# Rebuilding the router stretch between the mixer and the experts of a hybrid decoder layer, and widening the weight ring from fourteen to sixteen slots

## The edit

- The `h2` tokens are normed tile by tile; each of the four turns gets a bank of its own (two of `pt`, two of `pu`) and holds four blocks of one token tile, where it held two blocks of both tiles in the two banks of `pt`.
- For the logits the split tokens are stationary and the router's 64 columns move, so the result has tokens in the partitions; the turn back is left out, and one more reduce on VectorE adds the two parts.
- The chosen experts `m_sel` and the triangle `strict` are held as fp32r and so are the operands of the rank products.
- VectorE makes the ranks and `p_tr` first and the gates after them; `bank_read`, for which expert 0 waits, is signalled after the gates.
- TensorE gathers blocks 0 and 1 ahead of expert 0 and the other six in pairs ahead of its slabs 0, 1 and 2; the gates are turned after slab 3.
- The ring has 16 slots. The two new ones lie on the memory of `LN2`, `N2SQ` and what follows, and `ROUTE` and `WROUTER` move.

```diff
-SLOTS = 14
+SLOTS = 16
...
-ROUTE, WROUTER, BDOWN, BRAW = 5632, 6656, 9216, 10240
+ROUTE, WROUTER, BDOWN, BRAW = 6144, 5120, 9216, 10240
...
+        m_sel = over_mixer("m_sel", work_at, ROUTE, [P, NT, EXPERTS])
+        strict = over_mixer("strict", work_at, ROUTE + 512, [P, P])
...
+        h2_bank = [pt[:, 0, :], pt[:, 1, :], pu[:, 0, :], pu[:, 1, :]]
...
-        slots += [freed[:, RING * part + q, :, :] for q in LAST for part in range(2)] + [w(H2, 2048, 4)]
+        slots += [freed[:, RING * part + q, :, :] for q in LAST for part in range(2)] + [w(LN2, 2048, 4), w(LN2 + 2048, 2048, 4), w(H2, 2048, 4)]
...
+                elif at in (SLOTS - 3, SLOTS - 2):
+                    sp.wait_ge(h2_ready, NT)
+                    sp.wait_ge(small_split, 2)
...
-            pe.wait_ge(h2_ready, 2)
             h2 = w(H2, 2048, NT)
-            turns_of_tokens(TURNS["h2"], lambda t, k: h2[:, t, P * k:P * (k + 1)], 4)
-            pe.wait_ge(turn_lo, 12 + 2 * G)
+            for r in range(4):
+                t, q = divmod(r, 2)
+                if q == 0:
+                    pe.wait_ge(h2_ready, t + 1)
+                for m in range(4):
+                    mm = pe.transpose(h2_bank[r][:, P * m:P * (m + 1)], h2[:, t, P * (4 * q + m):P * (4 * q + m + 1)], ident[:, :])
+                mm.then_inc(turn_out, 1)
             pe.wait_ge(small_split, 2)
-            narrow_product(oT)
-            narrow_back(1)
+            for t in range(NT):
+                pe.wait_ge(turn_lo, 8 + 2 * G + 2 * (t + 1))
+                for part in range(2):
+                    for k in range(KD):
+                        mm = pe.matmul(pb[:, 384 + 2 * SH * t:384 + 2 * SH * (t + 1)], oT[part][:, k, P * t:P * (t + 1)], small[:, k, :],
+                                       start=part == 0 and k == 0, stop=part == 1 and k == KD - 1)
+            mm.then_inc(narrow_out, 1)
 
             pe.wait_ge(chosen, 1)
-            m_sel = w(ROUTE, 64, NT)
-            strict = w(ROUTE + 512, P)
-            pe.matmul(pb[:, 64:96], strict, m_sel[:, 0, :], start=True, stop=True)
-            pe.matmul(pb[:, 96:128], strict, m_sel[:, 1, :], start=True, stop=False)
-            pe.matmul(pb[:, 96:128], ones[:, :], m_sel[:, 0, :], start=False, stop=True)
+            every = ones[:, :].bitcast(F32R)
+            pe.matmul(pb[:, 64:96], strict[:, :], m_sel[:, 0, :], start=True, stop=True)
+            pe.matmul(pb[:, 96:128], strict[:, :], m_sel[:, 1, :], start=True, stop=False)
+            pe.matmul(pb[:, 96:128], every, m_sel[:, 0, :], start=False, stop=True)
             for t in range(NT):
-                mm = pe.matmul(pb[:, 128:160], ones[:, :], m_sel[:, t, :], start=t == 0, stop=t == NT - 1)
+                mm = pe.matmul(pb[:, 128:160], every, m_sel[:, t, :], start=t == 0, stop=t == NT - 1)
             mm.then_inc(rank_out, 1)
...
-                slab(0, xe)
-                slab(1, xe)
-                slab(2, xe)
-                slab(3, xe)
+                for s in range(4):
+                    if first:
+                        first_blocks(range(2 * s + 2, min(2 * s + 4, KD)))
+                        first_rows_in(2 * s)
+                        first_rows_in(2 * s + 1)
+                    slab(s, xe)
+                if first:
+                    turn_gates()
                 turn_one_hot()
...
             pe.wait_ge(p_ready, 1)
-            first_gather()
-            turn_gates()
+            first_blocks((0, 1))
...
-            dve.wait_ge(ln2_in, 16)
-            norm(resid, 16, w(LN2, D), w(H2, 2048, NT), h2_ready, 7)
+                if t == 0:
+                    dve.wait_ge(ln2_in, 16)
+                norm(resid, 16, w(LN2, D), w(H2, 2048, NT), h2_ready, 7, (t,))
...
-            link(dve.tensor_tensor(logit, pb[:, 384:448].rearrange("p (t e) -> p t e", t=NT),
+            link(dve.tensor_reduce(logit, pb[:, 384:512].rearrange("p (t q e) -> p t e q", t=NT, q=2), AX.X, ALU.add))
+            link(dve.tensor_tensor(logit, logit,
                                    br_row[:, :].rearrange("p (a e) -> p a e", a=1).broadcast_to([P, NT, EXPERTS]), ALU.add))
...
-            one_hots(0, 0, 0, 0).then_inc(p_ready, 1)
             dve.wait_ge(cleared, 1)
             bias_select(0, 0)
+            dve.wait_ge(rank_out, 1)
+            rk = w(ROUTE + 64, 64, NT)
+            link(dve.tensor_scalar(rk, pb[:, 64:128].rearrange("p (t e) -> p t e", t=NT), 1.0, None, ALU.add))
+            link(dve.tensor_tensor(rk, rk, m_sel[:, :, :], ALU.mult))
+            link(dve.tensor_scalar(slot[:, :, 0:EXPERTS], rk, -1.0, None, ALU.add))
+            dve.tensor_copy(count[:, :], pb[:, 128:160])
+            one_hots(0, 0, 0).then_inc(p_ready, 1)
+            dve.wait_ge(route_exp, 1)
+            link(dve.tensor_reduce(den[:, 0:2], ex, AX.X, ALU.add))
+            link(dve.reciprocal(den[:, 2:4], den[:, 0:2]))
+            link(dve.tensor_tensor(ex, ex, den[:, 2:4].rearrange("p (t a) -> p t a", a=1).broadcast_to([P, NT, TOPK]), ALU.mult))
+            link(dve.tensor_tensor(hot3, hot3, column(ex), ALU.mult))
+            link(dve.tensor_reduce(gate[:, :, 0:EXPERTS], by_e, AX.X, ALU.add))
+            gates_of(0, 0, 0)
+            dve.nop().then_inc(d_lo, 1)
+            dve.nop().then_inc(bank_read, 1)
```

More of the change, by code:

```diff
@@ L899, in gather, with first_blocks @@
                 return mm
-            def first_gather():
-                for c in range(KD):
+            def first_blocks(blocks):
+                for c in blocks:
                     if c >= 2:
@@ L905, in first_gather, with first_rows_in, turn_gates @@
                     gather(c, 0, (pb, pa)[c % 2][:, 0:T]).then_inc(first_out[c % 2], 1)
+            def first_rows_in(c):
+                pe.wait_ge(first_read[c % 2], c // 2 + 1)
+            def turn_gates():
                 for q in range(2):
                     pe.wait_ge(first_read[q], KD // 2)
+                pe.wait_ge(gates_split, 1)
+                for t in range(NT):
+                    mm = pe.transpose(pa[:, P * t:P * (t + 1)], gate4[:, t, :, :].rearrange("p a e -> p (a e)").bitcast(F32), ident[:, :])
+                mm.then_inc(weights_t, 1)
             def open_accumulators():
@@ L1013, in expert @@
                 slab(11, actT)
[L1015 to L1019, removed]
             pe.wait_ge(bias_split, 2)
@@ L1287, in _ @@
             for r in range(4):
-                turned(TURNS["h2"] + r, oT[0][:, 2 * r:2 * r + 2, :], 2)
+                t, q = divmod(r, 2)
+                act.wait_ge(turn_out, TURNS["h2"] + r + 1)
+                act.activation(oT[0][:, 4 * q:4 * q + 4, P * t:P * (t + 1)], h2_bank[r].rearrange("p (a b) -> p a b", a=4),
+                               ACT.Copy).then_inc(turn_hi, 1)
             for t in range(NT):
@@ L1291, in _ @@
                 act.activation(h2s[0][:, t, :], w(H2, 2048, NT)[:, t, :], ACT.Copy).then_inc(h2_hi, 1)
-            narrow_turned(2)
             act.wait_ge(route_exp_arg, 1)
@@ L1393, in turned_lo, with norm @@
                 dve.tensor_tensor(dst, pt[:, n % 2, :].rearrange("p (a b) -> p a b", a=2), hi_part, ALU.subtract).then_inc(turn_lo, 1)
-            def norm(src, st, weight, dst, ready, roots):
-                for t in range(NT):
+            def norm(src, st, weight, dst, ready, roots, tiles=range(NT)):
+                for t in tiles:
                     dve.wait_ge(root, roots + t)
@@ L1700, in _ @@
                 dve.tensor_tensor(v, pu[:, bank_of(n) + t, :], v, ALU.add).then_inc(x2_ready, 1)
-            dve.wait_ge(ln2_in, 16)
-            norm(resid, 16, w(LN2, D), w(H2, 2048, NT), h2_ready, 7)
+                if t == 0:
+                    dve.wait_ge(ln2_in, 16)
+                norm(resid, 16, w(LN2, D), w(H2, 2048, NT), h2_ready, 7, (t,))
             for r in range(4):
-                turned_lo(TURNS["h2"] + r, oT[1][:, 2 * r:2 * r + 2, :], oT[0][:, 2 * r:2 * r + 2, :])
+                t, q = divmod(r, 2)
+                dve.wait_ge(turn_hi, TURNS["h2"] + r + 1)
+                place = (slice(None), slice(4 * q, 4 * q + 4), slice(P * t, P * (t + 1)))
+                dve.tensor_tensor(oT[1][place], h2_bank[r].rearrange("p (a b) -> p a b", a=4), oT[0][place], ALU.subtract).then_inc(turn_lo, 1)
             for t in range(NT):
@@ L1711, in _ @@
             dve.memset(gate[:, :, :], 0.0)
-            link(dve.tensor_tensor(w(ROUTE + 512, P), upper[:, :], ident[:, :], ALU.subtract))
+            link(dve.tensor_tensor(strict[:, :], upper[:, :], ident[:, :], ALU.subtract))
             logit = w(ROUTE + 64, 64, NT)
@@ L1736, in _, with gates_of, one_hots @@
             by_e = hot.rearrange("p (t j e) -> p t e j", t=NT, j=TOPK)
[L1737 to L1757, removed]
+            with nc.allow_low_precision(reason="each sum is zero or one"):
+                dve.tensor_reduce(m_sel[:, :, :], by_e, AX.X, ALU.add).then_inc(chosen, 1)
+            def gates_of(i, g, buf):
                 four = bass.ds(i * TURNED + GROUP * g, GROUP)
```

(14 more changed lines are left out.)

## The computation

```python
x = x + jnp.matmul(mixed, w_out[layer])
h2 = rms_norm(x, ln2_w[layer]).reshape(b * l, d)
x = x + moe_ffn(h2, w_router[layer], b_router[layer], w_gate_up[layer], b_gate_up[layer],
                w_down[layer], b_down[layer]).reshape(b, l, d)

# in moe_ffn (256 tokens, d = 1024, 32 experts, TOP_K = 4)
logits = jnp.matmul(h, w_router).astype(jnp.float32) + b_router.astype(jnp.float32)
top_vals, top_idx = lax.top_k(logits, TOP_K)
gates = jax.nn.softmax(top_vals, axis=-1)
# the tokens of each expert are gathered; then for each expert e:
gu = jnp.matmul(xblk, w_gate_up[e]) + b_gate_up[e]
g = jnp.minimum(gu[:, 0::2], SWIGLU_LIMIT)
u = jnp.clip(gu[:, 1::2], -SWIGLU_LIMIT, SWIGLU_LIMIT)
act = (u + 1.0) * (g * jax.nn.sigmoid(SWIGLU_ALPHA * g))
return jnp.matmul(act, w_down[e]) + b_down[e]      # weighted by the gates and summed per token
```

## Baseline

| | |
|---|---|
| median of three runs | 1435.18 us |
| the profiled execution's own time | 1436.37 us |
| span in the profile | 1434.5 us |
| PE busy | 1302.0 us, 91% |
| DVE busy | 461.8 us, 32% |
| ACT busy | 347.2 us, 24% |
| HBM read | 468.12 MB |
| q1, the queue of the slabs | 464.02 MB, 83.2% of 16 engines |
| chain that ended last | DMA 49%, PE 44%, DVE 3% |

### One profiled run, no edit

How to read it: one execution, slowest core, us unless ns; L and a number is a source line. 1 busy time by engine, 2 the same in 40 slices (tenths; PEclk the granted TensorE clock), 3 DMA queues, 4 the chain that set the end, 5 groups by cost and what they waited for, 6 DMA issues and landing times.

```text
span 1434.5 us, 16275 instructions
## 1 busy us (share of the span) xinstructions
PE 1302.0 (91%) x6657; PEld 658.4 (46%) x6657; DVE 461.8 (32%) x832; ACT 347.2 (24%) x588; POOL 48.1 (3%) x74
## 2 busy tenths in 40 slices
PE   5999999999996999989889898988888988888986
PEld 4877799888775333323223233223233323232322
DVE  4757667776765111111111111111111111111111
ACT  4654476456532111111101111101111100111110
POOL 3000001021300000000000000000000000000000
PEclk9999999999997999999999999999999999999999
DMA  8453444434494999999999999999999999999996
GB/s 257 149 171 121 132 145 161 164 120 173 140 350 165 393 409 409 409 409 409 409 409 409 409 409 409 409 409 409 409 409 409 409 409 409 409 409 409 410 409 245
DMA packets 136609, 470.31 MB, mean 328 GB/s; under 512 B 7572, under 2 KB 7648, under 8 KB 136528
## 3 DMA queue, kind: packets, MB, share of 16 engines
q1 hardware_dynamic: 134736, 464.02, 83.2%
q0 software_dynamic: 1792, 5.18, 1.4%
HBM read 468.12 MB, written 1.05 MB: 327 GB/s over the span
## 4 chain that ended last, share of the span: by engine, by line
DMA 49%; PE 44%; DVE 3%; SPq 1%; ACT 1%; issue 1%; DVEq 0%; ACTq 0%
PE pu L587 16%; PE pt L942 14%; DMA freed<-in_w_gate_up 14%; DMA raw<-in_w_gate_up 8%; DMA work<-in_w_gate_up 7%; DMA freed<-in_w_down 5%; DMA beyond_rows<-in_w_gate_up 5%; PE pu L625 5%; DMA raw<-in_w_down 4%; DMA beyond_rows<-in_w_down 3%; DMA gate_s<-in_w_gate_up 3%; DMA work<-in_w_down 1%; SPq L457 1%; PE pb L897 1%; PE pt L651 1%
## 5 line engine op out<-in xcount | busy, mean ns | idle before, releaser
L942 PE MATMUL pt<-freed,xeT 128*64 128x512 f32 x848 | 203.5, 604 | 28.9 <-DMA freed<-in_w_gate_up 28.9
L1781 DVE TENSOR_SCALAR gm<-pt 128x256 f32<-128x256 f32 x64 | 27.2, 425 | 512.3 <-PE pt L942 512.3
L587 PE MATMUL pu<-w_hi,part_a 128*128 128x512 f32 x512 | 169.8, 404 | 7.3 <-DVE w_lo L1375 5.4
L942 PE MATMUL pt<-raw,xeT 128*64 128x512 f32 x600 | 144.3, 604 | 21.1 <-DMA raw<-in_w_gate_up 21.1
L1375 DVE TENSOR_TENSOR w_lo<-raw,w_hi 128x2048 fp32r<-128x2048 f32 x56 | 128.7, 2317 | 48.9 <-ACT w_hi L1055 48.9
L942 PEld LDWEIGHTS pt<-freed,xeT 128*64 128x64 f32 x848 | 52.2, 136 | 145.9 <-DMA freed<-in_w_gate_up 75.7
L1798 DVE SCALAR_TENSOR_TENSOR d_parts<-pt,g_row,d_parts 128x512 fp32r<-128x512 f32 x32 | 24.0, 751 | 280.9 <-ACT d_parts L1330 280.9
L942 PE MATMUL pt<-freed,actT 128*64 128x512 f32 x448 | 106.2, 602 | 8.0 <-DMA freed<-in_w_down 7.5
L587 PEld LDWEIGHTS pu<-w_hi,part_a 128*128 128x128 f32 x512 | 98.2, 192 | 31.7 <-issue 9.2
L1055 ACT ACTIVATE w_hi<-raw 128x2048 fp32r<-128x2048 f32 x56 | 105.6, 1906 | 24.3 <-PE pu L587 22.2
L587 PE MATMUL pu<-w_lo,part_a 128*128 128x512 f32 x256 | 101.4, 396 | 0.0
(11 more groups left out here) (286 smaller groups left out, 1467.4 us busy)
## 6 DMA issues: line engine op xcount, KB each, us to landing
freed<-in_w_gate_up SPq DMA_DIRECT2D x106, 1024.0 KB, 18.6
raw<-in_w_gate_up SPq DMA_DIRECT2D x75, 1024.0 KB, 18.6
freed<-in_w_down SPq DMA_DIRECT2D x56, 1024.0 KB, 18.6
raw<-in_w_in SPq DMA_DIRECT2D x40, 1024.0 KB, 5.1
beyond_rows<-in_w_gate_up SPq DMA_DIRECT2D x38, 1024.0 KB, 18.6
raw<-in_w_down SPq DMA_DIRECT2D x36, 1024.0 KB, 18.5
work<-in_w_gate_up SPq DMA_DIRECT2D x19, 1024.0 KB, 18.5
gate_s<-in_w_gate_up SPq DMA_DIRECT2D x18, 1024.0 KB, 18.7
```

The costliest lines, as they stand in the source:

```text
L587: last_mm = pe.matmul(dst, stat_parts[a], move_parts[b], start=first and q == 0, stop=last and q == 2)
L942: mm = pe.matmul(pt[ROWS * b:ROWS * (b + 1), bank, :], operand[:, k, :], in_rows[at][:, kk, N * b:N * (b + 1)], start=s == 8 and kk == 0, ...
L1781: dve.tensor_scalar(gm[:, :], gu[:, :, 0], LIMIT, None, ALU.min).then_inc(gm_ready, 1)
```

## Expected

The slabs, arriving at 409 GB/s, bound the expert stretch, so the stream's restart and the slabs fetched before it set the end. Sum: 5.1 + 2.8 + 1.9 = 9.8 us, so 1425.3 us; range 1421.5 to 1430.0.

## Measured

Faster: a run takes 0.91% less time than it did.

The changed kernel takes 1423.77 us (median of five runs, 1422.76 to 1424.13) against 1436.27 us for the kernel before in the same comparison. The ratio is 0.9909 with a 95% interval of 0.9892 to 0.9926: faster by 12.5 us, where the forecast was 9.8 us. The profiled span went from 1434.5 to 1421.9 us, by 12.6 us.

A forecast was written before the change was run, and what follows sets the result against it.

The forecast's parts named there:

- The bound: Expert stretch: slabs arriving at 409 GB/s bound the kernel; the end follows the stream's restart, less what was fetched before it.
- The slots: Slab ring: two more slots take two slabs from the stream after the restart, worth 5.1 us in full.
- Ready one-hot matrices: Router stretch: `p_tr` ready at about 451.3 us instead of 454.13, which is 2.8 us earlier.
- Ranks in one pass: Router's rank products: two passes took 2.36 us; in one pass each they take about 1.2 us.
- The spread gathers: Start of expert 0: two gathered blocks ahead instead of eight let the stream start 1.9 us earlier relative to `p_tr`.
- the price of a pair of blocks between the slabs: Expert 0: the other six gathered blocks delay slabs 0 to 2 by 1.7 us each.
- The fear for the other side: VectorE's gates and odd-block copies delay gathers and first slabs; restart over 10 us late, 1443 us; no chance of its own.

## Looking back

### Why the prediction was right

The main cause of the 12.5 us is that the stream of expert weights stands still for a shorter time. It is the limit from the first expert on, at 409 GB/s in every trace, and it stands still from the moment all slots are full until the first slabs have been multiplied. The change moved its restart (the start that the first slabs allow it, at the stream's own pace of a slab in 2.56 us) from 463.8 to 455.7 us of the span, and had two more slabs in SBUF by then. With this account the end is the restart, plus 2.56 us for each slab still to load, plus a constant of about 22 us. The traces of six kernels, with restarts from 455.2 to 463.8 us and 14 or 16 slots, agree with it within 0.7 us.

- **The bound.** The forecast said that the slabs bound the kernel and that only the restart and the slabs fetched before it count. The traces bear it out: PE was busy for 178 us of 200 in the expert stretch before and after, and its total work hardly changed (1302.0 and 1298.7 us).
- **The slots, forecast 5.1 us.** With the 16 slots alone the kernel took 1430.5 us against 1434.7, 4.2 us faster (2.6 to 6.2), and with everything but the slots 1428.1 us, 4.3 above the changed kernel. In the traces the spans differ by 4.6 us (slots alone against before) and 4.4 us (after against all but the slots) beyond what the restarts account for. So the slots brought somewhat less than 5.1 us in each pair, by an amount that is no larger than the scatter of 0.7 us. The steady rate did not rise.
- **Ready one-hot matrices, forecast 2.8 us earlier.** They came 5.0 us earlier in the trace, but 1.3 of these are luck: they lie ahead of the router, in unchanged products that happened to run at 1.2 GHz between 408 and 412 us in the profiled execution before and at 2.4 GHz in the one after. From the last mixer product to the first gathered block it was 21.95 us before and 18.19 after: 3.75 us. So this term was too small by 0.95 us. The forecast gave each of the 32 logit products the 0.23 us of the old ones and had them start at 438.1 us; they took 0.21 each, which is 0.5 us, and began as soon as tile 1 was turned, after 1.5 us of turns and not 2.0. This second half is the clock again and no merit of the change: in the changed kernel with 14 slots, and in the one with eight blocks ahead, the granted clock was 0.50 throughout the turns, they took 1.97 us, and from the last mixer product to the first block it was 18.52 us.
- **Where in the router.** The forecast counted turns and logits together, and so hid that they pull in opposite directions. Before, all four turns waited for both tiles and shared two banks, with the splitting in between: 4.6 us. Now tile 0 is turned ahead of the wait for tile 1, and from tile 1's first turn to its last it is 1.5 to 2.0 us. The logits with tokens stationary cost 0.8 us more than the old form: put back alone, the old form took 9.1 us from turns to ranks instead of 9.9, and the kernel 1424.2 us, no different beyond the noise. Ranks in one pass gave 1.1 us (2.35 to 1.27), as forecast, and the order of VectorE's work about 0.5. These two are read from the traces before and after; no run put them back alone.
- **The spread gathers, forecast 1.9 us.** Measured 3.0 to 3.1: from the first block to the restart it was 9.56 us before and 6.49 after, and with all eight blocks put ahead again the kernel took 1427.6 us with 9.46 us there. The mis-sized number is the price of a pair of blocks between the slabs, taken as 1.7 us from the blocks of before. Those ran at 1.2 GHz; by the time of the spread ones the granted clock was at 2.4 GHz from 453 us on, and a pair took 1.30, 1.15 and 1.15 us.
- **The fear for the other side.** It was that the gates and the copies of odd blocks, one behind another on VectorE, would hold up the first slabs and bring 1443 us. They did not hold PE: the bias product of expert 0, which waits for the gates, began at 451.27 us, in the instant in which the second block ended, and PE was busy without a gap from 450 to 460 us.

The sum in the profile: 1.3 (clock ahead of the router) + 3.75 + 3.05 + 5.1 = 13.2 us, of which 12.6 arrived; 0.6 us is the remainder that the account doesn't explain. Without the clock ahead of the router the profiled gain is about 11.3 us, and the two halves measured apart (slots alone, all but the slots) give 4.2 + 6.6 = 10.8 us. The change's own part may thus be nearer to 11 us than to 12.5, but the interval of the timed comparison (10.6 to 15.5 us) holds both. Against the profiled 12.6 us the forecast of 9.8 was low by the two mis-sized terms (0.95 and 1.15 us) and by the 1.3 us of clock, and high by the 0.6 us.

### What to carry to other kernels

When a stream is the limit, look for the stretch in which it stands still, and count two things only: when the first slots come free at the stream's own pace, and how many slabs lie ready by then. Work that must come early can be spread between the first slabs, as long as each slab's end stays near the pace of the stream. An experiment that puts one form back alone is worth its run even when the whole went well: here it showed that one of the parts, the new form of the logits, cost 0.8 us in the trace.

### What the runs showed of the hardware that was not expected

At a granted clock of 0.50, which is the level of 1.2 GHz, the spacing of fp32r products with 128 stationary columns did not depend on how many columns moved: 0.21 us with 32 columns (ranks), 6.78 / 32 = 0.21 with 64 (logits) and 0.85 / 4 = 0.21 with 256 (gathered blocks). With 64 stationary and 256 moving columns, in the old form of the logits, it was 3.66 / 16 = 0.23. Narrow moving operands were no cheaper here, so 32 products cost nearly twice 16. The Trainium skill, "TensorE: Matmul & The Clock Gate", section "LDWEIGHTS (loading the stationary operand)", says that a weight load goes by the stationary operand's columns, at columns / 1.2 in ns; an estimate by that page for 128 columns is 107 ns. The independence from the moving columns fits with a spacing set by the load, but the 0.21 us is twice that estimate, and the measurement decides. Half as many stationary columns did not shorten the spacing either, so the load alone can't set it in that form. What sets the 0.21 us was not tried.

The fall and rise of the granted clock also differed between executions with the same code at that place. The first slab after the gathered blocks took 1.87 us in the changed kernel, at 1.00 from 453 us on. It took 2.34 us in the one with 14 slots, where the clock was still at 0.51 between 452 and 453 us, while the slab ran.
